# Tables of a chunked scan in a decoder layer: small loads first, the powers made once, eight single periods with two buffers

**Profiler page.** One profiled execution on the slowest core, in us unless ns is written; L12 is line 12 of the kernel. 1 busy time (PEld: TensorE's weight loads), 2 busy tenths in 40 slices (PEclk: granted clock), 3 DMA queues, 4 the chain that ended last, 5 costly groups with the idle time before them and its releaser, 6 DMA issues.

```text
span 2064.5 us, 26212 instructions; the slowest of 8 cores (2053.0 to 2064.5 us)
## 1 busy us (share of the span) xinstructions
PE 1736.1 (84%) x8760; PEld 822.0 (40%) x8760; DVE 955.4 (46%) x3044; ACT 562.2 (27%) x617; POOL 397.3 (19%) x537
## 2 busy tenths in 40 slices
PE   0066877887878796958699999999999999999995
PEld 0022333443333463634244444444444444444442
DVE  4666577767776453672443312421143113411237
ACT  1324445444444311454426210001100110011111
POOL 0443003334433000463072000000000000000000
PEclk9988999998898898989999999999999999999998
DMA  9333323554455616255159444444444444444304
GB/s 164 58 72 58 66 42 54 111 107 79 80 96 115 102 22 161 80 105 91 40 162 157 72 81 73 79 75 78 76 76 77 75 79 74 80 73 81 62 1 163
DMA packets 47171, 175.19 MB, mean 85 GB/s; under 512 B 6016, under 2 KB 7488, under 8 KB 41792
## 3 DMA queue, kind: packets, MB, share of 16 engines
q0 software_dynamic: 28368, 124.66, 36.6%
q1 hardware_dynamic: 18672, 48.85, 8.3%
HBM read 279.24 MB, written 18.91 MB: 144 GB/s over the span
## 4 chain that ended last, share of the span: by engine, by line
PE 59%; DVE 18%; DMA 10%; ACT 7%; issue 5%; POOL 0%; SPq 0%; DVEq 0%; ACTq 0%; POOLq 0%
PE PA L742 31%; PE PB L742 15%; DMA arena<-rowt 5%; PE PA L584 4%; ACT arena L853 3%; DVE arena L1158 3%; DVE arena L1023 2%; PE PA L551 2%; DVE arena L1193 2%; DMA rowt<-arena 2%; PE PA L545 2%; DMA arena<-xp 1%; PE PA L716 1%; DVE arena L1230 1%; DMA arena<-tab 1%
## 5 line engine op out<-in xcount | busy, mean ns | idle before, releaser
L742 PE MATMUL PA<-arena 128*128 128x512 bf16 x3152 | 696.5, 380 | 3.4 <-DVE arena L1449 2.1
L545 PE MATMUL PA<-arena 128*128 128x512 bf16 x1792 | 432.5, 404 | 122.1 <-DVE arena L1151 101.9
L742 PEld LDWEIGHTS PA<-arena 128*128 128x128 bf16 x3152 | 308.3, 98 | 374.9 <-issue 6.9
L742 PE MATMUL PB<-arena 128*128 128x512 bf16 x1456 | 323.7, 379 | 0.0
L545 PEld LDWEIGHTS PA<-arena 128*128 128x128 bf16 x1792 | 181.7, 103 | 348.9 <-issue 172.1
L1494 DVE TENSOR_TENSOR arena<-arena 128x512 bf16<-128x512 bf16 x128 | 54.3, 424 | 382.3 <-ACT arena L997 382.3
L442 POOL DMA_DIRECT2D arena<-slabs x144 | 76.2, 535 | 796.2 <-PE PA L742 525.2
L1193 DVE SCALAR_TENSOR_TENSOR arena<-PB,arena 128x128 bf16<-128x128 f32 x896 | 193.4, 285 | 63.4 <-PE PB L504 63.3
L742 PEld LDWEIGHTS PB<-arena 128*128 128x128 bf16 x1456 | 142.5, 98 | 171.8
L997 ACT ACTIVATE arena<-PA 128x512 bf16<-128x512 f32 x86 | 51.4, 598 | 469.6 <-PE PA L742 469.6
L584 PE MATMUL PA<-arena 128*128 128x512 bf16 x512 | 118.9, 387 | 20.1 <-DVE arena L1230 20.1
(11 more groups left out here) (207 smaller groups left out, 1417.6 us busy)
## 6 DMA issues: line engine op xcount, KB each, us to landing
arena<-slabs POOLq DMA_DIRECT2D x144, 512.0 KB, 5.3
arena<-xp POOLq DMA_DIRECT2D x32, 1024.0 KB, 11.8
arena<-rowt SPq DMA_DIRECT2D x32, 256.0 KB, 12.8
arena<-w_uv POOLq DMA_DIRECT2D x4, 2048.0 KB, 16.9
arena<-xT SPq DMA_DIRECT2D x16, 512.0 KB, 12.6
yT<-arena SPq DMA_DIRECT2D x32, 256.0 KB, 2.4
tab<-arena SPq DMA_DIRECT2D x8, 768.0 KB, 10.8
arena<-tab SPq DMA_DIRECT2D x8, 768.0 KB, 7.6
```

The source lines that it names most:

```text
L545: i = e.matmul(bank[2 * (k % 2) + h], lhsT=xr[n % 4][:, 2048 * cc + 128 * kk:2048 * cc + 128 * kk + 128], rhs=Wssm[:, kk, 512 * h:512 * h ...
L742: i = e.matmul(bank[tail_bank(G)], lhsT=lhs(k), rhs=rhs[k][:, 512 * th:512 * th + 512], start=(k == 0), stop=(k == len(rhs) - 1))
```

**Starting point.**

| what | value |
|---|---|
| median of 3 runs | 2067.64 us (2066.23 to 2069.4) |
| the profiled execution | 2066.0 us |
| its slowest core, span | 2064.5 us (core 5; the others 2053.0 to 2062.7) |
| PE busy | 1736.1 us (84%) |
| DVE busy | 955.4 us (46%) |
| ACT busy | 562.2 us (27%) |
| POOL busy | 397.3 us (19%) |
| granted TensorE clock, mean of core 5 | 0.951 |

**Task.**

```
h = rmsnorm(x);  z = h @ w_in              # 2048 -> 3072: ssm | u | v
y_ssm = s5_mixer(z[:1024])                 # 64 groups x 16 channels, 64 complex states each
y_sgu = sgu_mixer(z[1024:])                # gelu, layernorm, causal mixing in chunks of 128
x = x + concat(rmsnorm(y_ssm), rmsnorm(y_sgu)) @ w_out
x = x + square(relu(rmsnorm(x) @ w_up)) @ w_down
y = rmsnorm(x)
s5: a_bar = exp(lam*dt); state[t] = a_bar*state[t-1] + b_bar*u[t]
    y = gelu(real(state @ c) + d*u);  y * sigmoid(y @ glu_w + glu_b)
```

**Patch.** Order and buffers change, in five places:

- GpSimd waits for BH and for the first three groups of broadcast rows before it issues the weights and pieces. VectorE makes wt(0), wt(1) and eh(0) to eh(2) before the first weight scaling; eh leaves n = 0.
- The vblocks and vreads of shift 0 and of shift 6 are spread by a table (SHARE): 3, 3, 3, 3, 2, 2 over blocks 10 to 15 and 56 to 61; R and F move by one n, to n = 8 to 10.
- Er and Ei depend only on the place within a group of 16 partitions, so one set "E8" is made (n = 10, 11) from 16 loads of 16 partitions, and spilled once (256 KB). T1 holds only UW (256 KB each).
- Tables are made one in each n (n = 13 to 20; transposes within blocks 24 to 38), with two buffers for U1, U2 and CU. wuv[0] is issued after piece 26 rather than 28.
- In the own stage T1 comes back in one load of 2 MB, E8 in eight loads of 16 partitions (256 KB each); wuv[1] waits for both, wuv[2] for the fold and T2[0] rather than only for block 63. wuv[3] comes in two halves around chain(3), and uvscale(3) waits for both.

```diff
+        SHARE = {0: (10, (3, 3, 3, 3, 2, 2)), 6: (56, (3, 3, 3, 3, 2, 2))}
+        def vplan(k):
+            for sh, (k0, cnt) in SHARE.items():
+                if k0 <= k < k0 + len(cnt):
+                    b = 16 * sh + sum(cnt[:k - k0])
+                    return [b], list(range(b + 1, b + cnt[k - k0]))
+            if 16 <= k < 56:
+                return [], [2 * (k - 8), 2 * (k - 8) + 1]
+            return [], []
...
 (SyncE)
-            e.wait_ge(s_R, 1)
             e.wait_ge(s_F, 1)
+            for r_, sem in ((0, s_lrow[0]), (1, s_trow[0])):
+                for b in range(8):
+                    e.dma_start(out=eset[r_][16 * b:16 * b + 16, :], in_=rowt_d[r_:r_ + 1, 8 * b:8 * b + 8, :]...partition_broadcast(16)...).then_inc(sem, 16)
+            e.wait_ge(s_E8, 1)
+            e.dma_start(out=E8_d[:, :], in_=E8).then_inc(s_spE, 16)
             for i in range(8):
-                if i:
-                    e.wait_ge(s_u1, i)
-                    e.wait_ge(s_kd, 2 * i)
-                rows(i, eset, 0)
...
+                e.dma_start(out=T1_d[i], in_=U1[i % 2]).then_inc(s_sp1[i % 2], 16)
+                if i < 6:
+                    e.wait_ge(s_ca, 2 * i + 2)
+                    e.dma_start(out=CU[i % 2], in_=CH_d[i + 2]...).then_inc(s_cu[i % 2], 16)
                 e.wait_ge(s_kd, 2 * i + 2)
                 e.wait_ge(s_ca, 2 * i + 2)
+                e.dma_start(out=T2_d[i], in_=U2[i % 2]).then_inc(s_sp2[i % 2], 16)
...
             e.wait_ge(s_tr, 112)
-            for u in range(3):
-                e.dma_start(out=set1[u], in_=T1_d[u]).then_inc(s_t1[u], 16)
+            e.dma_start(out=UWa.rearrange("p (u f) -> p u f", u=8), in_=T1_d.rearrange("u p f -> p u f")).then_inc(s_UW, 16)
+            for c in range(8):
+                e.dma_start(out=Ea[16 * c:16 * c + 16], in_=E8_d.rearrange("(u i) f -> i u f", u=8)).then_inc(s_Ea, 16)
+            e.wait_ge(s_fm, 1)
+            e.dma_start(out=set2[0], in_=T2_d[0]).then_inc(s_t2[0], 16)
+            e.wait_ge(s_Pm, 8)
+            for u in range(1, 3):
                 e.dma_start(out=set2[u], in_=T2_d[u]).then_inc(s_t2[u], 16)
 (GpSimd)
+            e.wait_ge(s_BH, 16)
+            e.wait_ge(s_lrow[2], 16)
+            e.wait_ge(s_trow[2], 16)
             for j in range(4):
                 e.dma_start(out=Wssm[:, 4 * j:4 * j + 4, :], ...)
...
-                if n >= 13 and n % 2 == 1 and done < 8:
+                if n >= 15 and done < 8:
+                    if i >= 2:
+                        e.wait_ge(s_sp2[i % 2], 16 * (i // 2))
...
             e.wait_ge(s_vb, 112)
+            e.wait_ge(s_UW, 16)
+            e.wait_ge(s_Ea, 128)
             e.dma_start(out=wuv[1], ...)
 (TensorE)
-                if i:
-                    e.wait_ge(s_kd, 2 * i)
+                if i >= 2:
+                    e.wait_ge(s_kd, 2 * i - 2)
                 for g in range(8):
                     o = e.transpose(out=b6b[:, 128 * g:128 * g + 128], ...)
...
+                    if h == 0:
+                        for b in v0:
+                            vblock(b)
+                        if 24 <= k < 40 and k % 2 == 0:
+                            uwt((k - 24) // 2)
+                for b in v1:
+                    vblock(b)
+                if 26 <= k < 42:
+                    kmm((k - 26) // 2, k % 2)
 (VectorE, in iteration n)
+                if 13 <= n < 21:
+                    kdone(n - 13, 0)
+                for b in vplan(2 * n + 1)[0] + vplan(2 * n + 1)[1]:
+                    vread(b)
+                if 13 <= n < 21:
+                    kdone(n - 13, 1)
+                if n == 10:
+                    angles(eset, s_trow[0], 48 + 128, iota_8, None)
+                if n == 11:
+                    e8()
```

More of the change, by code:

```diff
@@ L419, in pool @@
             e.wait_ge(s_h0, 1)
+            e.wait_ge(s_t2[0], 16)
+            e.dma_start(out=wuv[2], in_=wuv_d[2].rearrange("p (k c) -> p k c", k=16)).then_inc(s_wuv[2], 16)
             for q in range(3):
@@ L422, in pool @@
             e.wait_ge(s_uv, 16)
-            e.dma_start(out=wuv[3], in_=wuv_d[3].rearrange("p (k c) -> p k c", k=16)).then_inc(s_wuv[3], 16)
-            chain(3)
+            for hf in range(2):
+                e.dma_start(out=wuv[3][:, 8 * hf:8 * hf + 8, :], in_=wuv_d[3][:, 4096 * hf:4096 * hf + 4096].rearrange("p (k c) -> p k c", k=8)).then_inc(s_wuv[3], 16)
+                if hf == 0:
+                    chain(3)
             e.wait_ge(s_Pm, 16)
@@ L541, in pe @@
                     e.wait_ge(s_wsd, 16)
+                v0, v1 = vplan(k)
+                if v0 + v1 and k % 8 == 0:
+                    e.wait_ge(s_zt, k)
                 for h in range(2):
@@ L1195, in vread, with e8 @@
                 i.then_inc(s_tr, 1)
[L1197 to L1200 removed]
+            def e8():
                 a_, t_, si_, co_ = eset
@@ L1236, in dve @@
                 hangles(i)
+            wt(0)
+            wt(1)
+            for i in range(3):
+                eh(i)
             wscale(0)
-            for i in range(4):
+            for i in range(2, 5):
                 wt(i)
             wscale(1)
-            for i in range(4, 8):
+            for i in range(5, 8):
                 wt(i)
@@ L1253, in dve @@
                     otree(31)
+                for b in vplan(2 * n)[0] + vplan(2 * n)[1]:
+                    vread(b)
+                if n == 28:
                     e.wait_ge(s_rqA, 1)
                     e.reciprocal(out=rcx[:], in_=rcx[:]).then_inc(s_rq2, 1)
-                if n in (6, 7):
-                    for b in range(4):
-                        vread(8 * (n - 6) + b)
-                elif n >= 8:
-                    vread(4 * (n - 4))
-                    vread(4 * (n - 4) + 1)
                 if n + 2 < 28:
@@ L1268, in dve @@
                         wt(i)
-                if n == 0:
-                    for i in range(3):
-                        eh(i)
                 if n == 1:
@@ L1283, in dve @@
                         eh(i)
-                if n == 7:
-                    for b in range(12, 16):
-                        vread(b)
-                if n == 6:
-                    for b in range(4, 8):
-                        vread(b)
-                if n == 7:
+                if n == 8:
                     tt(Rm.rearrange("p (e g) -> p e g", e=8), over(lr_, 8), ramp(rampR, 8), ALU.mult)
@@ L1369, in tq @@
                 o.then_inc(s_Q, 1)
-            hm1, hm2, hm3 = [A(28 + 0.5 * i, 128, F32).rearrange("p (v g) -> p v g", v=2) for i in range(3)]
+            hm1, hm2, hm3 = [A(58 + 0.5 * i, 128, F32).rearrange("p (v g) -> p v g", v=2) for i in range(3)]
             for n in range(32):
```

172 lines of the change are left out of this document (73 added, 99 removed).

**Predicted.** The history stage was taken as bound by a 43 us loop per table (two n) around the rowt load, no engine full. Terms -31 - 15 + 9 - 47 - 4 - 14 - 9 = -111 took 2067.6 to 1957 us; range 1932 to 2000.

**Outcome.** The kernel now needs 3.3% less time.

The changed kernel is faster. The ratio of its time to that of the kernel before is 0.9665, 95% interval [0.9635, 0.9695], which by the 2067.6 us of before is 1998 us, 69 less. Measured again later it was 0.9669 [0.9655, 0.9684]. The forecast was 1957 with a range of 1932 to 2000: right in sign, inside the range by some 2 us at its upper end, outside the 1940 to 1978 of the sum's own bounds, and 41 us too low. Of the run that holds GpSimd back only a stretch of the timeline is compared, since both dies ran at a lower clock in its profiled execution (0.91 over the whole, 2086.0 us).

The account below looks back on a forecast made before the run.

Parts of the forecast that it names:

- Term 1: Head: weights held back let the small rowt loads through, so the first matmul comes earlier; -31 us (-20 to -36).
- Term 2: Vreads of shift 0 spread over blocks: three n from n = 5 to 8 take 47 us; -15 (-10 to -17).
- Term 3: R, F and E8 at n = 8 to 11: a new wait for sixteen loads; +9 us (0 to +20).
- Term 4: One table in each n with double buffers, a table n taking 21.5 us; -47 us (-34 to -61).
- Rival (a): Longer table n: contention also reaches wt, vread and GpSimd, a table n 25 us; 1996 us in all; chance 0.20.
- Term 5: Own blocks: eight blocks and a reciprocal behind three vreads take 62 us; -4 us (-6 to +3).
- Term 6: Reload of T1 and E8: E8 lands at +13, uvgroup 4 at +29 after uvgroup 0; -14 us (-16 to +9).
- the alternative: E8 reload into 16 partitions reaches 4 of 16 ports: 19 us for E8, reload gain -8, sum 1963 us.
- Term 7: wuv[3] in halves: the second eight uvscale(3) operations ready 9 us earlier for uvgroup 24; -9 us (-15 to +3).

Follow-up runs that it names:

- E8: Not a run: the buffer with the one set of Er and Ei made at n = 10, 11, spilled once and reloaded in the own stage; no time of its own.
- the experiment on the head: GpSimd's three waits at the head removed from the changed kernel, so the projection weights go out at once: 2027.7 us.
- the light GpSimd: Changed kernel with three quarters of GpSimd's CA and CB work left out of tables 2 to 7: 1969.6 us.
- the last version: Changed kernel with kdone, E8, rowt-load and GpSimd edits combined, plus fold chain on GpSimd and uvscale(3) at uvgroups 20 and 22: 1911.8 us.

**Why the prediction was right and where it failed.**

The sign and the mechanism were right: the loop around the rowt load was the bound. No load of rowt stands in the chain any more, and VectorE waits for one only once, 5.9 us at n = 10. The point failed by 41 us (47 in the profiled execution). Half of that lies in terms 4 and 7, and in both GpSimd runs beside critical operations of VectorE; by the experiments with the PSUM operand and with GpSimd held back that is most of the two, though not all.

**Term 1** held in its size (-29.6 of -31) and in its reason, by the experiment on the head. **Term 2** fell 4 short: 50.8 instead of 47 for three n; which of its waits was mis-sized no run tells apart. **Term 3** had the right mechanism and 3.5 us too little (1.2 by the median of the cores). SyncE's issue of sixteen loads took 7.6 us, and VectorE waited 5.9 for them; two loads instead of sixteen, with the other place for E8, gave 4.7 back.

**Term 4** is the step that failed: "kdone(0) 1.95: 11.55". The row was of an n in which GpSimd had stopped, while the prediction itself said two sentences earlier that GpSimd covers the tree. Carried to kdone that is 4.43 us for a table's eight multiply-adds instead of 2.25 (26.6 and 13.5 us for six tables). Taken away, it gives back 1.9 of the 2.5 us between 24.0 and 21.5; the rest fits the trees, which were put at 4.7 and reach 6.12 where all four adds meet GpSimd. Rival (a) had this size (25 for a table n, 1996 in all), nearer to the measured time than the forecast, but laid it on wt, vread and GpSimd, not on kdone, so its number is luck in part. The "against" given there, that vreads take one operand from PSUM, was right (one of their multiply-adds takes 0.284 us here and 0.285 beside the light GpSimd), and is just what separates vread from kdone. The prediction also took the place of the tree and the vreads inside the bank-6 chain as given; moving kdone shows that 3 to 4 us of a table n hang on that order alone.

The Trainium skill's rule (SBUF — State Buffer, section "SBUF: two separate sides"), that VectorE with two SBUF inputs and GpSimd share a locked port pair, fits what was found: an input in PSUM ends the effect. The same section counts an operation in one of VectorE's two-port modes as well, with which the stretched uvscale, one SBUF input only, would agree; the trace doesn't show the mode. Its price as I had worked it out, one whole GpSimd operation of 1.27 us for each add, was too high: the trace has 0.7 to 0.9 for an add that meets GpSimd, a tree of 6.12 where all four adds meet it instead of 8, and 4.65 on average.

**Term 5** forecast -4 and gave -0.5: PE waits some 4 us for a vread that stands behind otree(30) and otree(31) on VectorE. I had counted the vreads ahead of the reciprocal, not the trees ahead of the vreads. No run tested it.

**Term 6** gave -9 of -14 on the slowest core, and -12.4 by the median of the cores. E8 landed at +19.8 and not at +13. By the Trainium skill (SBUF — State Buffer, section "Door 1: The DMA port swizzle") I had -8 as the alternative, and for the slowest core that was the nearer one; loads of all 128 partitions brought it down, in line with the rule, though all eight narrow loads were under way together. The wider loads also took longer to issue (9.5 us for the eight, 6.5 before), and what in their shape makes them land earlier no run separates. The second half of the step, the fold chain between pmul(0) and pmul(1), I had priced and taken as given; off VectorE it is worth the other 10 us (30.5 to 20.0).

**Term 7** failed in its reason. The halves bought nothing since VectorE waits for both before it scales either, and the later half only landed later; the 19 us of wait are mostly GpSimd's rows beside uvscale and tq (11.47 instead of 2.19, and 4.33 instead of 0.76), and held back they cost nothing that the last version shows. Of the 6.6 us after uvgroup 24, 1.9 are waits of the last tq (2.9 against 1.0) and 1.9 a wait for slabs of the output weights (3.1 against 1.2); the rest is no larger than the difference between cores.

**What to carry to other kernels.**

When a duration is taken from a row, look at what the other engines did in that row: the same four operations took 1.14 and 3.56 us within 25 us of each other. Where VectorE and GpSimd must work side by side, give the short operations of the critical chain an operand in PSUM, and put them ahead of long work that nobody waits for; that took a table n from 24.0 to 16.7 us, 58 us over eight tables, where the new loop itself had brought 23. And when a stage is compared before and after, take all the cores: the slowest core alone made two terms here look worse than they were. A wait that vanishes at one instruction must be looked for at the next user of the same bank before the edit is called a gain.

**What the runs showed of the hardware.**

- A 128x128 multiply-add with both inputs in SBUF costs 0.28 us alone (1.14 for four) and 0.79 to 0.89 beside GpSimd (3.16 and 3.56 for four); with one input in PSUM it costs 0.28 beside GpSimd too (13.5 for 48).
- In a tree of four bf16 adds that met GpSimd throughout, each add, with both inputs in SBUF, lost 0.7 to 0.9 us, nearly whatever its size (0.29 to 1.00 for 128x256, 0.69 to 1.57 for 128x1024, 1.23 to 2.11 for 128x2048). The largest lost between 0.1 and 1.7 in other trees. A tensor_scalar with a single bf16 input is hit as well: eight of 128x512 took 11.47 instead of 2.19.
- Eight loads that fill 128 partitions each, with the same pieces of 2 KB, landed 2 MB in 20.5 us beside another 2 MB; eight into 16 partitions each took 25.0 to 33.8.
